# SSM products in half-array tiles, local before carried, and two score heads in turn

### Which function is being tuned?

```python
# s5_branch: 32 groups of 16 channels, 64 complex states each
bu = einsum('gpc,blgc->blgp', bb, uf)              # re and im
h  = associative_scan(abar, bu) + acum * h0        # re and im
y  = einsum('gcp,blgp->blgc', c_re, h_re) - einsum('gcp,blgp->blgc', c_im, h_im) + d * uf
y  = gelu(y); y = y * sigmoid(y @ w_glu + b_glu)
# sink_attention: 2 kv heads of 64, 4 query heads each
s = einsum('...qhgd,...khd->...hgqk', q, k) * HEAD_DIM ** -0.5   # masked
p = exp(s - m) / (sum(exp(s - m)) + exp(sink - m))
o = einsum('...hgqk,...khd->...qhgd', p, v)
```

### Which lines change?

S and the local products run in tiles of 128 rows by 64 columns of the array, one per group, with 40 columns each. The carried products run in tiles of 64 rows by 128 columns, read straight from the scan's array: the block layout, its two copies and its zeros go. Local products come first; the carried ones follow in four passes, the two halves on different banks. S takes four banks' jobs instead of eight and one eviction each. The scores of the second head move behind y; prompt and sample scores, and the value products, take both heads in turn. ScalarE reads y's banks only when all four are done.

```diff
-        jobs += [(l, f"S{n}") for n in range(8)]
+        jobs += [(l, f"S{n}") for n in range(4)]
...
-        jobs += [(l, x) for x in ("ktok", "sc00", "sc01", *[f"y{n}" for n in range(4)],
+        jobs += [(l, x) for x in ("ktok", "sc00", *[f"y{n}" for n in range(4)], "sc01",
...
-        Hblk = R1[:, 1280:1280 + 2560].rearrange("p (r i h j) -> p r i h j", r=2, i=NI, h=2)
-        Hpad = R1[:, 1280 + 2560:1280 + 2560 + PAD]
...
-                for n in range(8):
-                    job, r, q = f"S{n}", n % 2, n // 2
+                for n in range(4):
+                    job, r, half = f"S{n}", n % 2, n // 2
                     pe.wait_ge(*work.room(l, job))
-                    pe.wait_ge(*work.taken(l, f"WB{n}"))
-                    for i in range(4):
-                        g = 2 * (4 * q + i)
-                        ins = mm(work.bank(l, job)[:, i * NPAIR:(i + 1) * NPAIR], WB[:, q, r, i, :],
-                                 Upad[:, g * J:g * J + NPAIR], True, True)
+                    for q in (2 * half, 2 * half + 1):
+                        pe.wait_ge(*work.taken(l, f"WB{2 * q + r}"))
+                        for i in range(4):
+                            at = (4 * (q % 2) + i) * J
+                            for h in range(2):
+
+                                rows = slice(h * NST, (h + 1) * NST)
+                                ins = mm(work.bank(l, job)[rows, at:at + J], WB[:, q, r, i, rows],
+                                         U[:, 2 * (4 * q + i) + h, :], True, True, True)
                     ins.then_inc(work.filled(l, job), 1)
 
                 pe.wait_ge(cache_in, l * 16 + 16)
@@ -992,75 +990,84 @@
                     modulations(l, f"za{m}")
 
 
-                for kv in range(KV):
-                    rows = slice(kv * HD, (kv + 1) * HD)
-                    job = f"sc0{kv}"
-                    pe.wait_ge(*work.room(l, job))
-                    for i in range(NQ):
-                        ins = mm(work.bank(l, job)[:, i * P:(i + 1) * P], qT[rows, i, 0:P], kT[rows, 0:P], True, True)
-                    ins.then_inc(work.filled(l, job), 1)
-
-
-                def carried(n):
+                def scores(parts):
+
+
+                    for job, kv, n, i in parts:
+                        rows = slice(kv * HD, (kv + 1) * HD)
+                        first, keys = (4, P) if n is None else (2, SEQ)
+                        if i == 0:
+                            pe.wait_ge(*work.room(l, job))
+                        q = qT[rows, i, 0:P] if n is None else qT[rows, 2 * n + i, P:SEQ]
+                        ins = mm(work.bank(l, job)[:, i * keys:(i + 1) * keys], q, kT[rows, 0:keys], True, True)
+                        if i == first - 1:
+                            ins.then_inc(work.filled(l, job), 1)
+
+                scores([("sc00", 0, None, i) for i in range(NQ)])
+
+
+                def local(n):
 
                     pe.wait_ge(*work.room(l, f"y{n}"))
                     for q in range(4):
                         i = 4 * n + q
+                        o = work.bank(l, f"y{n}")[:, q * 2 * J:(q + 1) * 2 * J]
+                        for h in range(2):
+                            for c in range(2):
+                                rows = slice(c * 64, (c + 1) * 64)
+                                mm(o[rows, h * J:(h + 1) * J], Toep[:, 2 * i + h, rows], U[:, 2 * i + h, :],
+                                   q == 0 and h == 0, False, True)
+
+                def carried(tiles, last):
+
+
+
+                    for q in range(4):
                         for r in range(2):
-
-                            at = 1280 + (r * NI + i) * 2 * J
-                            mm(work.bank(l, f"y{n}")[:, q * NPAIR:(q + 1) * NPAIR],
-                               Gm[:, r, i, 1:T + 1].rearrange("p t c -> p (t c)"), R1[:, at:at + NPAIR],
-                               r == 0 and q == 0, False, True)
-
-                def local(n):
-
-                    for q in range(4):
-                        i = 4 * n + q
-                        o = work.bank(l, f"y{n}")[:, q * NPAIR:q * NPAIR + 2 * J]
-                        for h in range(2):
-                            for c in range(4):
-                                rows = slice(c * 32, (c + 1) * 32)
-                                ins = mm(o[rows, h * J:(h + 1) * J], Toep[:, 2 * i + h, rows], U[:, 2 * i + h, :],
-                                         False, h == 1, True)
-                    ins.then_inc(work.filled(l, f"y{n}"), 1)
-
-                pe.wait_ge(H_ready, (l + 1) * 2)
-                carried(0)
-                carried(1)
+                            for h, n in tiles:
+                                i, half, at = 4 * n + q, slice(h * NST, (h + 1) * NST), (2 * q + h) * J
+                                ins = mm(work.bank(l, f"y{n}")[:, at:at + J],
+                                         Gm[half, r, i, 1:].rearrange("p t c -> p (t c)"),
+                                         Hst[half, r, i, :], False, True, True)
+                                if (q, r) == (3, 1):
+                                    ins.then_inc(work.filled(l, f"y{n}") if last else half_carried, 1)
+
                 pe.wait_ge(skew_in, (l + 1) * 2 * T * 16)
-                local(0)
-                carried(2)
-                local(1)
-                carried(3)
-                local(2)
-                local(3)
-
-
+                for n in range(4):
+                    local(n)
+                pe.wait_ge(H_ready, l + 1)
+                carried(((0, 0), (1, 1)), False)
+                carried(((0, 2), (1, 3)), False)
+                pe.wait_ge(half_carried, 4 * l + 2)
+                carried(((0, 1), (1, 0)), True)
+                pe.wait_ge(half_carried, 4 * l + 4)
+                carried(((1, 2), (0, 3)), True)
+
+
+                scores([x for i in range(2) for x in (("sc01", 1, None, 2 * i), ("sc10", 0, 0, i),
+                                                      ("sc01", 1, None, 2 * i + 1))])
+                scores([x for i in range(2) for x in (("sc11", 0, 1, i), ("sc12", 1, 0, i))])
+                scores([("sc13", 1, 1, i) for i in range(2)])
                 for kv in range(KV):
-                    rows = slice(kv * HD, (kv + 1) * HD)
-                    for n in range(2):
-                        job = f"sc1{2 * kv + n}"
-                        pe.wait_ge(*work.room(l, job))
-                        for q in range(2):
-                            ins = mm(work.bank(l, job)[:, q * 2 * P:(q + 1) * 2 * P], qT[rows, 2 * n + q, P:SEQ],
-                                     kT[rows, 0:SEQ], True, True)
-                        ins.then_inc(work.filled(l, job), 1)
-                for kv in range(KV):
-                    rows = slice(kv * HD, (kv + 1) * HD)
-                    job = f"ss{kv}"
-                    pe.wait_ge(*work.room(l, job))
-                    pe.wait_ge(*work.taken(l, "kcT0"))
-                    pe.wait_ge(*work.taken(l, "kcT1"))
-                    for hb in range(2):
-                        o = work.bank(l, job)[:, hb * (WIN + NS):(hb + 1) * (WIN + NS)]
+                    pe.wait_ge(*work.room(l, f"ss{kv}"))
+                pe.wait_ge(*work.taken(l, "kcT0"))
+                pe.wait_ge(*work.taken(l, "kcT1"))
+                for hb in range(2):
+                    for kv in range(KV):
+                        rows = slice(kv * HD, (kv + 1) * HD)
+                        o = work.bank(l, f"ss{kv}")[:, hb * (WIN + NS):(hb + 1) * (WIN + NS)]
                         mm(o[:, WIN:], qs[rows, hb * 4:hb * 4 + 4].rearrange("p b i t -> p (b i t)"),
                            kT[rows, SEQ:TOK], True, True, True)
-                        for q in range(4):
+                for hb in range(2):
+                    for q in range(4):
+                        for kv in range(KV):
+                            rows = slice(kv * HD, (kv + 1) * HD)
+                            o = work.bank(l, f"ss{kv}")[:, hb * (WIN + NS):(hb + 1) * (WIN + NS)]
                             ins = mm(o[q * 32:(q + 1) * 32, 0:WIN],
                                      qs[rows, hb * 4 + q].rearrange("p i t -> p (i t)"),
                                      kcT[rows, hb * 4 + q, :], True, True, True)
-                    ins.then_inc(work.filled(l, job), 1)
+                            if (hb, q) == (1, 3):
+                                ins.then_inc(work.filled(l, f"ss{kv}"), 1)
...
+                    for x, (n, tile) in enumerate(parts):
+                        for kv in range(KV):
...
+                for b in range(NB):
+                    for kv in range(KV):
+                        cols = slice(kv * HD, (kv + 1) * HD)
+                        mm(work.bank(l, "pvs")[cols, b * 32:(b + 1) * 32], vc[:, b, cols],
+                           PTc[:, kv, b // 4, b % 4 * 32:(b % 4 + 1) * 32], b == 0, False, True)
+                for hb in range(2):
+                    for kv in range(KV):
```

(59 more changed lines are left out.)

### What does the profiler show before the change?

One profiled execution on the slowest core, in us unless ns is written; L12 is line 12 of the kernel. 1 busy time (PEld: TensorE's weight loads), 2 busy tenths in 40 slices (PEclk: granted clock), 3 DMA queues, 4 the chain that ended last, 5 costly groups with the idle time before them and its releaser, 6 DMA issues.

```text
span 396.7 us, 8188 instructions
## 1 busy us (share of the span) xinstructions
PE 362.5 (91%) x3122; PEld 316.2 (80%) x3122; DVE 315.6 (80%) x660; ACT 191.9 (48%) x411; POOL 64.7 (16%) x58
## 2 busy tenths in 40 slices
PE   1996689999999799999999779999999999999992
PEld 1563489898888697977989769999997888779992
DVE  1649799987999967898599876889699589967862
ACT  2454165346453117787344555327632187863432
POOL 3200000020000460000499900000000000002430
PEclk9999869999999898999999959999999999999998
DMA  8999817897849967932993073492997379512303
GB/s 258 291 376 372 192 42 269 258 165 158 267 146 218 286 175 212 337 88 87 310 321 80 1 220 87 116 142 94 253 191 190 50 201 337 147 57 68 93 2 132
DMA packets 125125, 72.27 MB, mean 182 GB/s; under 512 B 63385, under 2 KB 111605, under 8 KB 124990
## 3 DMA queue, kind: packets, MB, share of 16 engines
q1 hardware_dynamic: 111118, 65.05, 61.7%
q10 hardware_dynamic: 13968, 6.69, 7.6%
HBM read 64.74 MB, written 6.59 MB: 180 GB/s over the span
## 4 chain that ended last, share of the span: by engine, by line
PE 61%; DVE 19%; SPq 5%; ACT 4%; DMA 4%; issue 3%; ACTq 1%; DVEq 0%
PE bank L694 55%; DVE w_lo L1700 4%; SPq L539 2%; DMA raw<-in_w_in 2%; DMA R<-in_x_sample 2%; PE bank L716 2%; ACT w_hi L1275 2%; PE bank L801 1%; SPq L596 1%; DVE sqsum L1648 1%; DVE R L2147 1%; DVE R L2083 1%; DVE R L2123 1%; ACTq L1425 1%; SPq L563 1%
## 5 line engine op out<-in xcount | busy, mean ns | idle before, releaser
L694 PE MATMUL bank<-h_hi,w_hi 128*128 128x320 f32 x448 | 139.3, 323 | 10.0 <-DVE h_lo L1903 8.4
L694 PE MATMUL bank<-h_lo,w_hi 128*128 128x320 f32 x448 | 135.3, 314 | 0.0
L694 PEld LDWEIGHTS bank<-h_hi,w_hi 128*128 128x128 f32 x448 | 86.4, 193 | 17.1 <-issue 11.5
L694 PEld LDWEIGHTS bank<-h_lo,w_hi 128*128 128x128 f32 x448 | 86.6, 193 | 0.2
L694 PE MATMUL bank<-h_hi,w_lo 128*128 128x320 f32 x448 | 82.4, 314 | 0.2 <-DVE w_lo L1700 0.2
L694 PEld LDWEIGHTS bank<-h_hi,w_lo 128*128 128x128 f32 x448 | 71.1, 192 | 0.4 <-DVE w_lo L1700 0.4
L1700 DVE TENSOR_TENSOR w_lo<-raw,w_hi 128x1024 fp32r<-128x1024 f32 x50 | 62.8, 1258 | 9.6 <-ACT w_hi L1275 9.3
L1275 ACT ACTIVATE w_hi<-raw 128x1024 fp32r<-128x1024 f32 x50 | 52.7, 1053 | 29.3 <-DMA raw<-in_w_in 15.0
L2351 POOL TENSOR_TENSOR ga<-xT,fing 128x320 f32<-128x320 f32 x4 | 6.5, 1630 | 140.2 <-DVE xT L2229 140.2
L1450 ACT ACTIVATE R<-R,sm 128x128 f32<-128x128 f32 (+2 forms) x40 | 17.6, 442 | 9.6 <-issue 5.8
L694 PE MATMUL bank<-R,Gm 128*128 128x96 f32 x128 | 17.4, 297 | 3.8 <-DVE R L2083 3.8
(11 more groups left out here) (332 smaller groups left out, 636.8 us busy)
## 6 DMA issues: line engine op xcount, KB each, us to landing
R<-in_w_ada SPq DMA_DIRECT2D x34, 512.0 KB, 6.3
raw<-in_w_in SPq DMA_DIRECT2D x32, 256.0 KB, 5.7
raw<-in_w_in SPq DMA_DIRECT2D x14, 512.0 KB, 6.4
raw<-in_w_out SPq DMA_DIRECT2D x32, 128.0 KB, 3.5
raw<-in_w_out SPq DMA_DIRECT2D x16, 256.0 KB, 3.7
raw<-in_w_ada SPq DMA_DIRECT2D x4, 512.0 KB, 7.7
R<-in_w_in SPq DMA_DIRECT2D x4, 512.0 KB, 10.9
raw<-in_w_glu SPq DMA_DIRECT2D x4, 512.0 KB, 5.1
```

The source lines that it names most:

```text
L694: return nc.tensor.matmul(out_, lhsT, rhs, start=start, stop=stop, skip_group_check=free)
```

### What were the times without the change?

| what | value |
|---|---|
| median of three runs | 401.95 us |
| profiled execution's own time | 398.49 us |
| its span | 396.7 us |
| PE busy | 362.5 us (91%) |
| DVE busy | 315.6 us (80%) |
| ACT busy | 191.9 us (48%) |
| chain that ended last | PE 61%, DVE 19%, SP queue 5%, ACT 4%, DMA 4% |
| granted TensorE clock, mean | 0.962 of full speed |
| 98 to 130 us: PE, DVE busy; DMA share | 31.62, 29.45 us; 0.83 |
| 134 to 146 us (y, layer 0): PE, DVE busy; DMA share | 12.00, 9.07 us; 0.89 |
| 304 to 316 us (y, layer 1): PE, DVE busy; DMA share | 11.98, 8.06 us; 0.21 |

### What happened to the run time?

Slower: a run takes 2.1% more time than it did.

The changed kernel takes 412.67 us (median of 4 runs, 406.57 to 420.82) against 400.9 us (4 runs, 398.12 to 405.17). The ratio is 1.0209, 95% interval 1.0139 to 1.0278: slower by 2.1%, where 387 us was forecast.

A forecast was written before the change was run, and what follows sets the result against it. TensorE waits for VectorE's scan, then runs products and scores unbroken; afterwards VectorE paces the path to the GLU. Gains 5 + 7 + 3 + 3.6 = 18.6 us, less about 4 for weight transfers, gave 387 us, range 378 to 397.

The forecast's parts named there:

- the price of the carried products and of all behind them: After the scan, only 128 half-height carried records remain, 3 to 6 us instead of 12; TensorE has y some 8 us earlier.
- The way to fail that the forecast named: Carried products: half-height tiles don't overlap, 0.12 us a record, 15 us a layer; about 400 us; no chance of its own.
- Local products in the wait for the scan: Before y in each layer: local products move into TensorE's 2.88 us wait, leaving only carried products after the scan.
- VectorE's wait for scores: VectorE between scan and GLU: loses the 3.59 us wait and the copies, about 5 us in layer 0, 7 in layer 1.
- The state products of layer 1: State products as 128 half-width records: 3 us instead of 7.4 a layer, 4 us less; counted for layer 1 only, as 3.
- The value products with both heads in turn: Probability-value products, two heads in turn: save about 1.8 us a layer on a PE-bound stretch, 3.6 us in the sum.
- the 18.6 us of forecast gain: Whole kernel: 5 + 7 (VectorE, layers 0 and 1) + 3 (state products) + 3.6 (value products), before weight transfers.
- What the weight transfers took back: Weight transfers, busy through most of layer 0's stretch, should take back about 4 us of the gain.

### Why was the prediction wrong?

The forecast was 387 us; the changed kernel took 412.67 us against 400.9 us for the kernel before, ratio 1.0209 (1.0139 to 1.0278).

**The main cause: TensorE's clock.** The carried products, cut to 40 columns each, bring the granted clock from 1.00 (2.4 GHz) to 0.50 (1.2 GHz) while TensorE is at work: at 144.8 us in layer 0, 5.8 us after the first of them, and at 312.0 us in layer 1, 2.9 us after. It stays at half through the scores, until 158.6 and 334.7 us. In layer 1 the carried products so took 12.2 us (309.1 to 321.3) and TensorE reached the next projection 12.0 us later than before (333.0 against 321.0 us); the span grew by 11.3 us. The number that shows it: with each carried product streaming 96 columns instead of 40, in the same tiles, count and order (the added ones are of no use to y), the kernel took 403.36 us, ratio to the kernel before 1.0015 (0.9945 to 1.0084), with all ten runs below the shortest of the changed kernel, and in layer 1 those products took 7.3 us at clock 1.00. More columns and less time: the loss hangs on how many columns these products stream, and it comes by way of the clock. Over all 128 rows with 40 columns the clock fell the same way (436.1 us, one run), so the half height is not what it takes. A weaker sign points the same way: with the 16 padding columns taken out of the kernel before, the ratio was 1.0082 (1.0009 to 1.0156), and in the profiled run, one of 408.11 us, the clock, once down in layer 0, stayed down for 17 us.

The Trainium skill, page "TensorE: Matmul & The Clock Gate", part on the HAM clock gate, says that "the default state is throttled, and activity releases the throttle". The trace agrees that the clock follows what TensorE does, between the two levels; but here it fell with the engine shown busy for 8.6 of 8.6 us (139.0 to 147.6 us), so the busy share in the profile does not foretell it.

**The step that failed: the price of the carried products and of all behind them.** The forecast put the 128 records at 3 to 6 us a layer, because 512 records of the small local tiles had overlapped in the trace (6.0 us busy), and so had y done some 8 us earlier. At full clock they need about 7 us: the changed kernel shows 76 of them in the 4.0 us from 140.0 to 144.0 us, and with 96 columns each they took 7.3 us. So the term was low by a little at full clock, and had no clock in it: measured were 8.6 us in layer 0 and 12.2 us in layer 1, and the scores behind them ran at half clock too. TensorE was done with y 1.9 us later in layer 0 (147.6 against 145.7 us) and 7.0 us later in layer 1 (321.3 against 314.3 us). The way to fail that the forecast named, half-height tiles that don't overlap and cost 0.12 us a record, is not what happened: at full clock a record took 0.053 us. The kernel before had shown both levels at this very place (0.56 from 133.6 to 137.5 us, 1.00 after); the forecast read busy times and no clock.

**Local products in the wait for the scan.** They were to fill a wait of 2.88 us. But they need the Toeplitz tiles, and in layer 0 these land only at 133.6 us: TensorE waited 3.44 us for them, with the scan done at 130.5 us, and began y at 133.60 us against 133.63 us before. The old order had hidden that transfer behind the carried products. Half-width tiles also made the local products dearer: 3.9 us a layer at full clock in layer 1, against 2.8 us before, in three parts of 0.73, 0.73 and 1.32 us. Putting only the order of the carried and local products back did not help (415.15 us): the waits before y shrank to 0.42 and 0.97 us, but the clock still fell.

**VectorE's wait for scores.** It was to lose a wait of 3.59 us and two copies, 5 us in layer 0 and 7 us in layer 1. (In layer 1 the wait of 3.73 us and the copies of 1.68 us make 5.4 us, so 7 us was high from the start.) The copies went, but the wait grew. With the second head's first score behind y, VectorE had nothing to do until 150.54 us: the wait became 12.39 us, and 12.07 us in layer 1. Only part of this is the clock: with the clock held in layer 1 by the products of 96 columns, VectorE still waited 6.53 us there, and the scores kept TensorE busy for 3.62 of 5.90 us. Their banks are freed by ScalarE, which now reads y only when all four banks are done.

**What was right.** The state products of layer 1 fell from 7.28 us to 3.93 us (4 us less was forecast, 3 us counted); in layer 1 this took back a part of the 5.7 us by which the stage began late, behind layer 0. The value products with both heads in turn took 4.3 us in place of 6.4 us (1.8 us less was forecast), and in layer 1, where they began 13.3 us late (364.02 against 350.73 us), the span ended 11.3 us late. Both gains are in the profile, and are smaller than the loss.

**What stays open.** With 96 columns streamed, the kernel only drew level with the one before, and the clock was not held throughout: in that run's profile it is at half for 11.7 us in layer 0 and for 7.0 us from 322.4 us in layer 1. Left over are those stretches, the wait for the Toeplitz tiles and the banks of the scores; they were seen in the traces, but no run frees those banks with the clock held, so how much of the 18.6 us of forecast gain could be had was not tried. An estimate is span times mean clock, 408.0 x 0.916 = 373.7 us against 396.7 x 0.962 = 381.6 us: some 8 us less at the same clock, if all of the span went with the clock, which it does not. What the weight transfers took back (4 us in the forecast) was not told apart.

### What carries over to other kernels?

Before cutting a TensorE stage into smaller products, read the granted clock of that stage and of the one behind it, and price the new products at either level; a change that leaves the array less to stream can lose more at half clock than it saves in work. Padding that looks like waste may be holding the clock: take it out alone, once, and look. And a step that is moved into a wait brings its own inputs' arrival time with it: look up when those land.

### What did the runs show of the hardware?

- The clock fell with TensorE shown busy all the time: 64x128 products by 40 columns, 76 records in 4.0 us at 1.00 (from 140.0 us) and, behind the fall, 60 in 6.0 us at 0.50 (315.0 to 321.0 us). The same fall came with 128x128 products by 40 columns: 59 records in 6.3 us at 0.97, then 75 in 15.8 us at 0.50.
- The same work could leave the clock where it stood. In one execution of the kernel before without its padding (408.11 us), full-height products of 80 columns with local ones between kept 1.00 in layer 1 (310.9 to 321.3 us) and stayed at 0.50 in layer 0 (136.0 to 153.0 us), behind a wait of 2.91 us. With 96 columns, in the same order, the clock was back at 1.00 in 3.9 us (kernel before, layer 0) and 5 us (half-width local tiles).
- Nor did the same work always bring it back alike. Behind waits of 3.44 and 3.41 us for the Toeplitz tiles, the same 128 local records ran at a mean clock of 0.68, and at 1.00 from 138 us, in the changed kernel, and at 0.50 throughout (133.3 to 140.2 us) in the one with wider carried products. So a single profile of layer 0 says little about how long the clock stays down there.
- 64x128 products on the two halves of the array in turn took 0.053 us a record (76 in 4.0 us), where a 128x128 product by 40 columns took 0.11 us (59 in 6.3 us). Streaming 96 columns instead of 40 cost them little at full clock: 128 records in 7.3 us, against 6.7 us at that rate. The Trainium skill, page "TensorEngine Tiling (Array Packing)", section on key properties, says that different tiles can load weights and multiply in parallel; the first two numbers agree with that, but no run here tells it from half-height products being cheaper by themselves.
